# Waits that name their own transfer's count, v's bias laid on its partitions by TensorE, and another order of loads and small jobs in a hybrid decoder step

**Trace summary.** One profiled execution on the slowest core, in us unless ns is written; L12 is line 12 of the kernel. 1 busy time (PEld: TensorE's weight loads), 2 busy tenths in 40 slices (PEclk: granted clock), 3 DMA queues, 4 the chain that ended last, 5 costly groups with the idle time before them and its releaser, 6 DMA issues.

```text
span 867.8 us, 16943 instructions; the slowest of 8 cores (858.7 to 867.8 us)
## 1 busy us (share of the span) xinstructions
PE 737.5 (85%) x6232; PEld 509.7 (59%) x6232; DVE 368.7 (42%) x760; ACT 271.9 (31%) x530; POOL 141.2 (16%) x154
## 2 busy tenths in 40 slices
PE   1360039999999998898989999999999999999996
PEld 1240016876575675667459568476485684764854
DVE  0220016676656665543244345343353453433523
ACT  2230014444132333224124235144152251441521
POOL 5020014024526342530000100000000000000000
PEclk9995559999989999899989999999999999999999
DMA  9999960059997965799911011020020110200001
GB/s 157 181 158 163 160 174 25 2 88 198 223 222 192 200 182 113 141 210 171 163 46 54 2 52 50 25 74 2 25 74 1 41 58 18 81 2 25 26 1 49
DMA packets 46987, 83.05 MB, mean 96 GB/s; under 512 B 2206, under 2 KB 31658, under 8 KB 46906
## 3 DMA queue, kind: packets, MB, share of 16 engines
q0 software_dynamic: 32304, 36.70, 29.9%
q1 hardware_dynamic: 14602, 45.27, 16.4%
HBM read 101.73 MB, written 16.96 MB: 137 GB/s over the span
## 4 chain that ended last, share of the span: by engine, by line
PE 75%; another core or an unknown queue 9%; DVE 5%; DMA 4%; issue 3%; ACT 2%; SPq 1%; POOL 1%; DVEq 0%; ACTq 0%; POOLq 0%
PE ps L311 67%; PE ps L866 3%; DMA arena<-w_ada 3%; DVE arena L322 2%; DVE arena L319 2%; ACT arena L316 2%; PE ps L431 1%; SPq L99 1%; PE ps L710 1%; PE ps L733 1%; DMA arena<-mod_scr 1%; DMA arena<-arena 1%; PE ps L556 1%; PE ps L624 0%
## 5 line engine op out<-in xcount | busy, mean ns | idle before, releaser
L311 PE MATMUL ps<-arena 128*128 128x256 bf16 (+2 forms) x4408 | 649.0, 309 | 81.3 <-DMA arena<-arena 58.5
L311 PEld LDWEIGHTS ps<-arena 128*128 128x128 bf16 (+1 forms) x4408 | 435.1, 100 | 281.3 <-issue 98.2
L319 POOL TENSOR_TENSOR arena<-arena 128x1 f32<-128x1 f32 (+3 forms) x100 | 106.6, 1069 | 626.6 <-DVE arena L392 479.8
L319 DVE TENSOR_TENSOR arena<-arena 128x256 bf16<-128x256 f32 (+5 forms) x352 | 160.0, 464 | 111.9 <-ACT arena L316 103.0
L316 ACT ACTIVATE arena<-ps,arena 128x256 f32<-128x256 f32 (+1 forms) x320 | 147.3, 473 | 143.1 <-PE ps L311 100.7
L316 ACT ACTIVATE arena<-arena 128x256 f32<-128x256 f32 (+4 forms) x101 | 77.0, 773 | 286.2 <-DVE arena L319 161.9
L319 DVE TENSOR_TENSOR arena<-ps,arena 128x512 f32<-128x512 f32 (+6 forms) x98 | 59.4, 610 | 184.6 <-PE ps L311 139.0
L322 DVE SCALAR_TENSOR_TENSOR arena<-arena 128x256 f32<-128x256 f32 (+4 forms) x118 | 96.0, 821 | 35.5 <-POOL arena L319 21.0
L316 ACT ACTIVATE arena<-ps 128x1024 bf16<-128x1024 bf16 (+5 forms) x56 | 45.6, 820 | 148.0 <-PE ps L431 82.2
L392 DVE TENSOR_SCALAR arena<-arena 128x1 f32<-128x1 f32 x46 | 7.0, 153 | 91.4 <-ACT arena L316 91.4
L322 DVE SCALAR_TENSOR_TENSOR arena<-ps,arena 128x256 bf16<-128x256 f32 (+1 forms) x64 | 31.0, 484 | 30.7 <-PE ps L311 18.9
(11 more groups left out here) (88 smaller groups left out, 112.6 us busy)
## 6 DMA issues: line engine op xcount, KB each, us to landing
arena<-x_p SPq DMA_DIRECT2D x32, 512.0 KB, 9.4
arena<-w_ff POOLq DMA_DIRECT2D x16, 1024.0 KB, 27.5
arena<-w_ada POOLq DMA_DIRECT2D x12, 1024.0 KB, 32.4
x_scr<-arena SPq DMA_DIRECT2D x16, 512.0 KB, 7.4
arena<-x_scr SPq DMA_DIRECT2D x16, 512.0 KB, 3.9
y_p<-arena SPq DMA_DIRECT2D x14, 512.0 KB, 2.8
arena<-w_in POOLq DMA_DIRECT2D x5, 1024.0 KB, 49.7
arena<-w_out POOLq DMA_DIRECT2D x2, 1024.0 KB, 51.5
```

The source lines that it names most:

```text
L311: ins = e.matmul(out, lhsT=l, rhs=r, start=(i == 0), stop=(i == n - 1))
L319: S.op(eng, lambda e: e.tensor_tensor(out=out, in0=in0, in1=in1, op=op), reads=reads, writes=writes)
```

**Starting point.**

| | before |
|---|---|
| time, median of 3 (us) | 873.25 (872.44 to 874.72) |
| time of the profiled execution (us) | 869.43 |
| its span, slowest core (us) | 867.8 |
| PE busy (us, share of the span) | 737.5 (85%) |
| DVE busy | 368.7 (42%) |
| ACT busy | 271.9 (31%) |
| POOL busy | 141.2 (16%) |
| q0, the weights' queue: MB moved | 36.70 |
| chain that ended last: PE; another core or an unknown queue; DVE; DMA | 75%; 9%; 5%; 4% |

**Reference program.**

```python
def layer(x, c, conv_prev, ...):
    mod = jax.nn.silu(c) @ w_ada + b_ada                  # (B, 6*D)
    sh1, sc1, gt1, sh2, sc2, gt2 = split(mod)
    h = rmsnorm(x, g_mix) * (1.0 + sc1) + sh1
    u, v, bg, cg, hin = split(h @ w_in)                   # five blocks of 512 columns
    u = gelu(u)
    v = rmsnorm(gelu(v) per head of 64, g_v)
    a_out = u * (tril(w_s) @ v per chunk of 128, per head, + b_s)
    y_conv, new_conv = short_conv(cg * hin, conv_prev, w_conv)   # width 3
    b_out = bg * y_conv
    x = x + gt1 * (concat([a_out, b_out]) @ w_out)
    h2 = rmsnorm(x, g_ffn) * (1.0 + sc2) + sh2
    x = x + gt2 * (square(relu(h2 @ w_ff1)) @ w_ff2)
    return x, v, new_conv

# prompt group: x (8, 2048, 1024), zero history; sample group: 128 single tokens with given history
y = rmsnorm(layer(...)[0], g_final)
```

**Change tried.** A wait on a transfer now names that transfer's own count instead of all that was issued on its semaphore so far. `landed` keeps a snapshot of a buffer's last transfer, and the loads of x tile 1 wait for w_ada piece 1 through it; tile 2's wait for w_in u in place of the w_ada slot 3; x_s and the state wait for w_in C in place of v, and stand later in the queue. v's bias: the shift's split columns are written twice into a zeroed operand of 34 columns (0, 1 and 32, 33), so that one matmul group gives the bias on partitions 0, 1 and 32, 33 of PSUM, and the low part is subtracted in place; vlo and its copy between partitions are gone. The norm of tiles 1 and 2 and the v groups are ordered anew, the sample jobs are moved closer together, the second pass's scale row is loaded inside the step of tile 6, before the next x load, and the evictions of the first B tile are handed out between the matmul groups of the second; the next B tile is loaded at group 8 instead of 4, and the prompt's conv state leaves later.

```diff
@@ -57,7 +57,7 @@
                 need[s] = max(need.get(s, 0), seq)
             else:
                 s = h[1]
-                need[s] = max(need.get(s, 0), self.dma_tot[s])
+                need[s] = max(need.get(s, 0), h[2])
 
         for b in reads:
             add(b.w, True)
@@ -113,6 +113,12 @@
         nb.w = None
         nb.r = list(hs)
 
+def landed(b):
+
+    n = Buf(b.name)
+    n.w = b.w
+    return n
+
 def bufs(*names):
     return [Buf(n) for n in names]
 
@@ -194,12 +200,11 @@
     bsrow3 = bsrow.rearrange("p (r t) -> p r t", r=4)
     bstmp, bstmp_b, _ = take("bstmp", 512, F32)
     bslo, bslo_b, _ = take("bslo", 512, BF16)
-    vlo, vlo_b, _ = take("vlo", 512, BF16)
     xS, xS_b, _ = take("xS", 128, F32)
     scS, scS_b, _ = take("scS", 128, F32)
     ind2, ind2_b, _ = take("ind2", 128, F32)
     sc2, sc2_b, _ = take("sc2", 8, F32)
-    slot7_b = [bsrow_b, bstmp_b, bslo_b, vlo_b, xS_b, scS_b, ind2_b, sc2_b]
+    slot7_b = [bsrow_b, bstmp_b, bslo_b, xS_b, scS_b, ind2_b, sc2_b]
     assert cur[0] <= save
     cur[0] = save
 
@@ -235,7 +240,7 @@
     xbc, xbc_b, _ = take("xbc", 128, F32)
     rowst, rowst_b, _ = take("rowst", 128, F32)
     blk, blk_b, _ = take("blk", 2, F32)
-    shT, shT_b, _ = take("shT", 16, BF16)
+    shT, shT_b, _ = take("shT", 8 * 34, BF16)
     shT3 = shT.rearrange("p (k t) -> p k t", k=8)
     bA, _, _ = take("bA", 16, F32)
     bA_b = {nm: Buf("bA_" + nm) for nm in "uChB"}
@@ -455,7 +460,7 @@
             ins = None
             for c in range(4):
                 for k in range(8):
-                    ins = e.matmul(bk[:, c * 2:c * 2 + 2], lhsT=w_in_g[nm][:, k, c * 128:(c + 1) * 128], rhs=shT3[:, k, :],
+                    ins = e.matmul(bk[:, c * 2:c * 2 + 2], lhsT=w_in_g[nm][:, k, c * 128:(c + 1) * 128], rhs=shT3[:, k, 0:2],
                                    start=(k == 0), stop=(k == 7))
             return ins
         S.op("pe", fn, reads=[shT_b, win_b[nm]], writes=[bkb])
@@ -466,10 +471,9 @@
     def v_bias():
 
         bk, bkb = next_bank()
-        S.op("pe", mm_group(bk[0:2, :], [(shT3[:, k, :], w_in_g["v"][:, k, :]) for k in range(8)]), reads=[shT_b, win_b["v"]], writes=[bkb])
-        S.op("dve", lambda e: e.tensor_copy(out=vbK[0:2, :], in_=bk[0:2, :]), reads=[bkb, vbK_b], writes=[vbK_b])
-        tt("dve", vlo[0:2, :], bk[0:2, :], vbK[0:2, :], ALU.subtract, [bkb, vbK_b], [vlo_b])
-        S.dma("sp", vbK[32:34, :], vlo[0:2, :], [vlo_b, vbK_b], [vbK_b], "vbK")
+        S.op("pe", mm_group(bk[0:34, :], [(shT3[:, k, :], w_in_g["v"][:, k, :]) for k in range(8)]), reads=[shT_b, win_b["v"]], writes=[bkb])
+        S.op("dve", lambda e: e.tensor_copy(out=vbK[0:34, :], in_=bk[0:34, :]), reads=[bkb], writes=[vbK_b])
+        tt("dve", vbK[32:34, :], bk[32:34, :], vbK[32:34, :], ALU.subtract, [bkb, vbK_b], [vbK_b])
 
     def bcol(nm, c):
         return bA[:, BA_COL[nm] + c:BA_COL[nm] + c + 1]
@@ -869,10 +873,8 @@
                     S.op("pe", fn, reads=f1T_b[p * 4:p * 4 + 4] + [ff2_b[p]], writes=[bkb])
             if 4 <= np_ < 7:
                 B_next(nxt, np_ - 4)
-        for j in range(2):
-            for n in range(2):
-                B_evict(tl, j, n, *bks[(j, n)])
-            B_final(tl, j)
+        ends = [lambda j=j, n=n: B_evict(tl, j, n, *bks[(j, n)]) for j in range(2) for n in range(2)]
+        return ends + [None, lambda: B_final(tl, 0), None, lambda: B_final(tl, 1)]
 
 
     NT = SEQ // TILE
@@ -927,12 +929,10 @@
     S.op("pool", lambda e: e.memset(z3[:, :, 0:2], 0.0), writes=z_b)
     memset(ones, 1.0, ones_b)
     memset(onesK[0:34, :], 1.0, onesK_b)
-    memset(vbK[0:34, :], 0.0, vbK_b)
+    memset(shT, 0.0, shT_b)
     load(bsrow3[0:2, :, :], b_s.rearrange("(r e) t -> e r t", e=2), [bsrow_b], "bsrow")
     S.dma("sp", sc2[0:2, 0:4], w_s[:, 0, 0:1].rearrange("(c e) o -> e (c o)", e=2), [], [sc2_b], "sc2", noncontig=True)
     S.dma("sp", sc2[0:2, 4:8], b_s[:, 0:1].rearrange("(c e) o -> e (c o)", e=2), [], [sc2_b], "sc2b", noncontig=True)
-    for j in range(2):
-        n_load(tA[1], j, after=[ff1_b[ADA_SLOT[0]]])
 
 
     act(cS, cS, AF.Silu, [cS_b], [cS_b])
@@ -965,10 +965,10 @@
     for j in range(2):
         n_tr(tA[0], j)
     ada_cols(0)
-    for j in range(2):
-        n_stats(tA[1], j)
     ada_cols(1)
     sh_split(0, shT3, [shT_b], 0)
+    sh_split(0, shT3, [shT_b], 32)
+    q1_in = landed(ff1_b[ADA_SLOT[1]])
     for q in (4, 5):
         ada_dma(q)
     for n in range(2):
@@ -976,13 +976,11 @@
     for q in (6, 7):
         ada_dma(q)
     for j in range(2):
-        n_load(tA[2], j, after=[ff1_b[ADA_SLOT[1]]])
-    load(gvB, g_v.partition_broadcast(128), [gvB_b], "gvB", after=[win_b["u"]])
+        n_load(tA[1], j, after=[q1_in])
+    for j in range(2):
+        n_load(tA[2], j, after=[win_b["u"]])
+    load(gvB, g_v.partition_broadcast(128), [gvB_b], "gvB")
     load(wst3, w_s.rearrange("h t s -> t h s"), wst_b, "wst")
-    load(xS, x_s.rearrange("t (k n) -> (t k) n", k=8), [xS_b], "xS", after=[win_b["v"]])
-    load(scS, sconv.rearrange("t (j n) -> (t j) n", j=8), [scS_b], "scS")
-    for j in range(2):
-        n_mod(tA[1], j)
 
     def setup_spatial():
         S.op("pool", lambda e: e.memset(ind2[0:2, :], 1.0), reads=[ind2_b], writes=[ind2_b])
@@ -1029,21 +1027,27 @@
     t0, t1, t2, t3 = tA[0:4]
     setup_spatial()
     win_bias("u")
+    for j in range(2):
+        n_stats(t1, j)
     for c in range(4):
         A_u(t0, c)
     for j in range(2):
+        n_mod(t1, j)
+    load(xS, x_s.rearrange("t (k n) -> (t k) n", k=8), [xS_b], "xS", after=[win_b["C"]])
+    load(scS, sconv.rearrange("t (j n) -> (t j) n", j=8), [scS_b], "scS")
+    S.op("pool", lambda e: e.affine_select(out=wst3, in_=wst3, compare_op=ALU.is_ge, fill=0.0, base=0,
+                                           pattern=[[0, 8], [-1, 128]], channel_multiplier=1), reads=wst_b, writes=wst_b)
+    for j in range(2):
         n_tr(t1, j)
+    v_bias()
+    for j in range(2):
+        n_stats(t2, j)
     for c in range(4):
         A_u(t1, c)
-    S.op("pool", lambda e: e.affine_select(out=wst3, in_=wst3, compare_op=ALU.is_ge, fill=0.0, base=0,
-                                           pattern=[[0, 8], [-1, 128]], channel_multiplier=1), reads=wst_b, writes=wst_b)
-    v_bias()
-    for j in range(2):
-        n_stats(t2, j)
+    for j in range(2):
+        A_v(t0, j)
     for j in range(2):
         n_mod(t2, j)
-    for j in range(2):
-        A_v(t0, j)
     for j in range(2):
         n_tr(t2, j)
     for j in range(2):
@@ -1056,10 +1060,10 @@
         A_v(t1, j)
     for j in range(2):
         A_spatial(t0, j)
-    for j in range(2):
-        A_vn(t1, j)
     for c in range(4):
         A_u(t2, c)
+    for j in range(2):
+        A_vn(t1, j)
     for j in range(2):
         A_v(t2, j)
     for j in range(2):
@@ -1128,6 +1132,8 @@
             A_v(tl, j)
         if mid is not None:
             reload(mid)
+        if nn is not None and nn["kind"] == "B":
+            bcast_load(4, g1B, g1B_b)
         for j in range(2):
             if nn is not None:
                 n_load(nn, j)
@@ -1179,28 +1185,25 @@
         lambda: ada_row(4),
 
         lambda: s_v2(),
-        ada_job(10, D1(2)),
+        lambda: (ada_job(10, D1(2))(), s_v3()),
         lambda: s_zout(ncs[:, 512:1024].rearrange("t (c n) -> t c n", c=4)),
-        ada_job(11, D1(3)),
-        lambda: s_v3(),
-
-        lambda: s_v4(),
+        lambda: (ada_job(11, D1(3))(), s_v4()),
         lambda: ada_row(5),
-        lambda: ff1_dma(4),
+
         lambda: s_wout(),
         lambda: (s_zout(nvs.rearrange("t (c n) -> t c n", c=4)), s_sq(x1sT, x1sT_b)),
-
         lambda: s_rs(),
-        None,
-        lambda: (s_mod(x1sT, x1sT_b, 4, 3), ff1_dma(6)),
+        lambda: ff1_dma(4),
+        lambda: s_mod(x1sT, x1sT_b, 4, 3),
+
         lambda: s_ff1(0),
         lambda: (s_ff1(1), alias_after([f1Ts_b], [xsT_b, zhist_b]), s_relu(0)),
+        lambda: ff1_dma(6),
     ])
     steady(3, None, tA[0], tA[4], tA[5])
     steady(4, tA[1], tA[2], tA[5], tA[6])
     steady(5, tA[3], tA[4], tA[6], tA[7])
     steady(6, tA[5], None, tA[7], tB[0])
-    bcast_load(4, g1B, g1B_b)
     steady(7, tA[6], None, tB[0], None)
 
     for p, nm in ((3, "C"), (4, "h"), (2, "B")):
@@ -1214,11 +1217,8 @@
     wout(tA[7])
     alias_after(ff2_b[5:7], wout_b)
 
-    bk5, bk5b = next_bank()
     hst = view(sw[4][2], 8, F32)
     S.op("dve", lambda e: e.tensor_copy(out=hst.rearrange("p (j c) -> p c j", j=2), in_=z3[:, :, TILE:TILE + 2]), reads=z_b, writes=[sw[4][1]])
-    S.op("pe", lambda e: e.transpose(bk5[0:8, 0:128], hst, identf), reads=[sw[4][1], identf_b], writes=[bk5b])
-    S.op("dve", lambda e: e.tensor_copy(out=xout[0:8, :], in_=bk5[0:8, 0:128]), reads=[bk5b], writes=[xout_b])
     alias_after([ff2_b[7]], z_b + [b for _, b, _ in aT])
     for p in range(5, 8):
         ff2_dma(p)
@@ -1227,17 +1227,28 @@
     alias_after([tmpA_b], [wmT_b, gvB_b])
     bcast_load(5, gt1B, gt1B_b)
```

(37 more changed lines are left out.)

**Forecast.** The prediction took PE to bound the kernel except near its start, where it waits 58.5 us. Its sum was 873.25 - 55 (start) + 3 (new waits) - 4 (scale row, evictions) = 817 us, 8 in 10 between 808 and 831.

**Outcome.** New time over old: 0.9306, so faster.

| | before | after |
|---|---|---|
| time, median (us) | 872.85 (870.59 to 874.72, 4 runs) | 813.6 (809.33 to 852.03, 4 runs) |
| ratio after to before | | 0.9306, interval 0.9251 to 0.9361 |
| the profiled execution (us) | 869.43 | 815.89 |
| its span, slowest core (us) | 867.8 | 814.4 |
| PE busy (us, share of the span) | 737.5 (85%) | 728.6 (89%) |

What follows compares the result with a forecast made beforehand.

Steps and rivals of the forecast that it cites:

- 55 for the start: Kernel's start: the first v group starts at 66 to 70 instead of 123.30, 53 to 57 us less.
- PE stood 58.5 us for the queue, not for data: Tile 0's first v group: bias low part ready at about 66.4 us, its copy stuck in SyncE's queue until 114.65.
- two causes, the wait and the copy of v's bias: Start: the wait now names the right transfer and v's bias needs no copy, which together remove the 58.5 us wait.
- tile 2's load waited because the scheduler took its slot's whole count: SyncE's queue: tile 2's load waited for its slot's whole count, hence w_ada piece 7; copies left at 114.65.
- I allow 3 us of new waits: After the first v group: C and h needed at about 90, in by about 80, B near 95; 3 us added.
- Together 4: Second pass's scale row loaded early saves part of 6.25 us, deferred evictions about 2; together 4 us less.
- The rest follows PE rigidly: After the start: later work moves along with PE, since its loads are issued behind PE's progress.

**Why the prediction was right, and where its sum was wrong.**

The forecast was 817 us (808 to 831), made as 873.25 less 55 for the start, plus 3 for new waits, less 4 for the scale row and the evictions. Measured: 813.6 us, ratio 0.9306. The main cause is one late wait at the head of an in-order queue: in SyncE's queue, tile 2's x load waited for w_ada piece 7, the last of the queued weights, and behind it stood g_v, w_s and every small copy, until 112.33 us. With only that load's wait changed to w_in u, the ratio to the kernel before was 0.9444, that is 48 of the 60 us. With the whole change but its scheduler line put back, so that tile 1's load, which then stands ahead of all those, waits for piece 7, the time was 865.66 us beside 867.78.

- **That PE stood 58.5 us for the queue, not for data: right.** In the changed kernel the queue is through with the x loads at 48.88, and the first v group was evicted at 64.67 us instead of 127.43; the forecast had it start at 66 to 70.

- **That the change takes away two causes, the wait and the copy of v's bias: wrong in the second.** v's bias put on its partitions by PE alone, with the waits as before, moved the first v group to 66.74 us, after which PE stood 55.14 us for tile 2; the ratio was 0.9988 (0.9961 to 1.0014). With the copy kept and only tile 2's wait changed, PE waited 10.1 us for the copy, and the biases of C and h, PE's next step that needs new weights, were still only 0.7 us (middle of the cores) later than in the changed kernel, since w_s held tile 2 until about the same time. The copy is a cost that another wait hides.

- **That tile 2's load waited because the scheduler took its slot's whole count: wrong in detail.** The scheduler's line alone changes no wait of the kernel before: tile 2's load is emitted after piece 7, so piece 7 is the slot's own last transfer. What frees the queue there is that the load names another buffer. The line counts only together with the snapshot for tile 1, whose load would otherwise take its slot's whole count, 32 instead of 16.

- **"I allow 3 us of new waits": too small.** It went by when C, h and B land, and those did not hold PE: C was in by 73.2 us, when the load that waits for it left (about 80 was forecast). It did not ask when w_s lands. In the changed kernel PE stood 12.7 us at tile 2's transposes on the slowest core (8.5 in the middle of the cores): GpSimd masks w_s before it takes tile 2's inverse root, and w_s came in 26.4 us after its issue. With w_s loaded ahead of tile 2, the wait was 4.1 us in the middle of the cores; the ratio, 0.9245 beside 0.9306, is not clear of the noise. At the biases of C and h the gain was 48.1 us (145.6 to 97.5, middle of the cores), where the sum had 52.

- **"Together 4" for the second pass's scale row and the first B tile's evictions: too small, with one term left out.** Behind the biases the change gained 10.2 us (middle of the cores): 8.4 up to the first w_ff2 matmul of the MLP pass and 1.8 from there to the end. Tried alone, the scale row's earlier load gave 0.9954 (4 us), and the list of sample jobs and weight loads between the tiles, for which the sum had no term, 0.994 (5 us). The 1.8 us (452.1 to 450.3) lie in the stretch in which the first B tile's evictions are handed out, which was not tried alone.

- **That 817 came so near is in part luck.** The start was put 4 us too high (52 for 48.1) and the rest 6 us too low (4 for 10.2); the two errors have opposite signs.

- **"The rest follows PE rigidly": right for the middle of the cores, not for each.** With only tile 2's wait changed, the stretch from the biases to the first w_ff2 matmul stayed at 264.5 us (264.7 before), although the DMA engines were now 86 to 93% busy in it instead of 76 to 79%. In the changed kernel, at 94 to 98%, it took 249.1 to 265.5 us by core; with w_s loaded ahead of tile 2, at 95 to 98%, 249.6 to 256.0. So busy DMA engines alone do not make the spread. The two longest cores of the changed kernel had a granted clock of 0.97 in it, the two shortest 0.99 and 1.00.

**What to carry to other kernels.**

When an engine waits long for a small copy, read the queue's own waits: the copy may be ready and stand behind a load whose wait is the real cause. Mending the copy then only hands the wait to the next one in the queue; mending the head of the queue brings most of the time (here 48 of 60 us). After that, list everything that the freed queue carries, with when each lands, also what another engine must process before PE's next need: the last of these, here w_s by way of GpSimd's mask, is the next wait.

**What the runs showed of the hardware.**

**The same load took longer while the weights moved.** w_s (512 KB) landed 9.5 us after its issue in the kernel before, when the weights' queue had just run dry, and 26.4 us after it in the changed kernel, amid the weights. The issues of both traces' starts (line, KB, us to landing), before and then after:

```profile
arena<-w_s SPq DMA_DIRECT2D x1, 512.0 KB, 9.5
```

```profile
arena<-w_s SPq DMA_DIRECT2D x1, 512.0 KB, 26.4
```

The Trainium skill, "DMA: Bandwidth & Descriptors", section "Issuing engines are not separate DMA queues", says that transfers from all issuing engines run on the same 16 DMA engines and interleave. These two numbers agree with it.

**PE stopped inside a group of matmuls, with nothing to wait for.** PE's timeline at one place of the program, before and after:

```profile
394.34 2.56 PE L311 MATMUL ps<-arena 128*128 128x256 bf16 x22
399.41 15.16 PE L311 MATMUL ps<-arena 128*128 128x256 bf16 x122 [2.51 <-issue]
```

```profile
339.72 2.56 PE L316 MATMUL ps<-arena 128*128 128x256 bf16 x22
347.87 16.32 PE L316 MATMUL ps<-arena 128*128 128x256 bf16 x122 [5.58 <-issue]
```

Such a stop falls at the same place of the program on several cores, inside a group whose operands are there. On these two cores it took 2.51 us before, and 5.58 us after, where the DMA engines were at 0.99 of their time. On the changed kernel's eight cores the stops of over 0.9 us between the biases and the first w_ff2 matmul add up to none (span 794.4 us) to 10.4 us (814.4 us), and the cores with the longest spans have the most, so that they make a part of the spread between cores. The DMA engines' busy share does not tell the cores with a stop from the others: at this place of the changed kernel a core with a stop of 4.76 us had it at 0.86, and a core without one at 0.92. The profile lists queues of kind "instruction" on the same DMA engines, so a late fetch of the program is a possible cause; no run here tried it.

The Trainium skill, "Runtime: NRT & Kernel Launch", section "Instruction fetch mechanics", says that the sequencer fetches the program in blocks by its own DMA queue and that the cost at a block's edge is mostly hidden. If these stops are such fetches, they were not hidden here.
